# Output of a hybrid recurrent decoder step: the sample rows laid over all 128 partitions and stored by one transfer, the last two channel blocks squared on ScalarE

## The chip, the cores and the metric

The kernel runs on one core of a Trainium2 chip. The metric is the device time of one execution in microseconds (us). Five engines take part: TensorE (PE in the profile, with its weight loads as PEld), VectorE (DVE), ScalarE (ACT), GpSimd (POOL) and SyncE (SP), which here does nothing but issue transfers. The transfers themselves are carried by 16 DMA engines.

## The reference

A two-layer decoder trunk is run on two groups of tokens: one prompt of 256 tokens (with 16 learned meta tokens ahead of it) and 8 samples of 8 tokens each, all with 2048 channels in float32. Each layer is a recurrent mixer and then a gated convolutional feed-forward block. What the change touches is the very end, the last normalisation of `x` after the second feed-forward block:

```
def rmsnorm(x, g):
    xf = x.astype(F32)
    y = xf * lax.rsqrt(jnp.mean(xf * xf, axis=-1, keepdims=True) + EPS)
    return (y * g.astype(F32)).astype(x.dtype)
...
        x = x + mix
        x, fb = conv_ffn(x, f_conv[l], g_ffn[l], w_up[l], w_gate[l], conv_f_w[l], conv_f_b[l], w_down[l])
        n_f.append(fb)
    y = rmsnorm(x, g_final)
```

The outputs of this stage are `y_prompt` (256 tokens by 2048 channels) and `y_sample` (8 by 8 tokens by 2048 channels, 0.524 MB).

## The kernel before

**Layout.** `X` holds the residual stream with channels on the partitions: 16 blocks of 128 channels (`DC = 16`), each 128 partitions by `T = 336` token columns (16 meta, 256 prompt, 64 sample columns). All matrix products take weight tiles of 128 channels by up to 8 blocks; a tile is loaded by SP into `raw`, split by ACT into a rounded part `wh` (L511) and by DVE into a remainder `wl` (L1104), and TensorE makes three products of each block (L1698 to L1700). There are four slots for tiles (`RING = 4`).

**The last product** is the third part of the second layer's down projection (`PH["down12"]`), 8 bodies of two channel blocks. While body i is computed, `to_tokens` turns the two finished blocks of body i - 1 round so that tokens stand on the partitions: ACT scales a block of `X` by `g_final` into `yg` (L716), TensorE turns it in three windows of 128 tokens (L1992), and ACT copies the three windows from PSUM into `yo[128, 3, 2048]` (L719). The third window is the last 128 columns of `X`, so the 64 sample tokens stand on partitions 64 to 127 of `yo[:, 2, :]`, with all 2048 channels behind one another; its other half is not used.

**The last body** (`last_down`) computes the prompt columns of the last two channel blocks first. The 64 sample columns of these two blocks come after that, turned the other way round: they arrive in PSUM bank 7 with tokens on partitions 64 to 127 already (L2013 to L2016, `samples_of`), and the semaphore `late_done` tells that they are complete.

**The sums of squares.** POOL adds up the squares of the blocks in `ssq`; TensorE sums them over the channels with a column of ones (L2024, one product per window), DVE turns the sum into a mean and its reciprocal, ACT takes the root (`rs3`). For the samples the last two blocks are missing from this sum: DVE copies them from PSUM into `XL` (L1674), squares them (L1675), adds the squares up (L1676), adds that to the mean (L1677), takes the reciprocal (L1678), and multiplies `XL` by `g_final` into `yo` (L1680). ACT takes the root (L922).

**The stores.** `PIECES` cuts `yo` into six pieces (three windows, two halves of the channels). Each is scaled by the row's root mean square on DVE (L1662) or ACT (L918), and SP stores it when it is ready (L500): four pieces of the prompt, 128 partitions by 1024 channels, then two pieces of the samples, 64 partitions by 1024 channels each. The last instruction of the program waits for all stores.

Of the kernel before, what the change touches and what calls it, by code (L numbers as in the profile page):

```python
# [24 lines left out]
P = 128  # L25
# [145 lines left out]
def build(nc, a, o):  # L171
    PH, _ = plan()
    ctx = ExitStack()
    with ctx:
# [88 lines left out]
        yo, GF, XL, S2, s2 = union(at_h, ("yo", [P, 3, D]), ("GF", [P, 2 * P]), ("XL", [P, 2 * P]), ("S2", [P, 2 * P]), ("s2", [P, 1]))  # L263
# [59 lines left out]
        late_done, y_late, gf_in = sem("late_done"), sem("y_late"), sem("gf_in")  # L323
# [69 lines left out]
        PIECES = [(t, slice(64 if t == 2 else 0, P), slice(c, c + D // 2)) for t in (0, 1, 2) for c in (0, D // 2)]  # L393
# [50 lines left out]
        def _(e):  # L444
# [59 lines left out]
        def _(e):  # L504
# [205 lines left out]
            def to_tokens(ph, i, j):  # L710
# [6 lines left out]
                elif not (isinstance(i, int) and i == 0):  # L717
                    e.wait_ge(y_t, i * 2 + (r + 1))
                    sc.activation(yo[:, :, ds(i * (2 * P) + (r - 2) * P, P)], bank[2 + r][:, 0:3 * P].rearrange("p (t n) -> p t n", t=3), ACT.Copy) \  # L719
                        .then_inc(y_c, 1)  # L720

            def ffn(l, gnext):
                for p, (f0, n) in enumerate(PARTS):
# [27 lines left out]
                    def down(i):  # L751
                        for j in range(4):
# [3 lines left out]
                            if last and gnext is None:  # L756
                                to_tokens(ph, i, j)
# [9 lines left out]
                    if last:  # L767
# [9 lines left out]
                        with e.Fori(5, ph.bodies - (l == 1)) as i:  # L777
                            down(i)
# [119 lines left out]
            for j in range(2):  # L898
                to_tokens(ph, 7, j)
# [15 lines left out]
            def scaled(k):  # L915

                t, rowsl, cols = PIECES[k]
                sc.activation(yo[rowsl, t, cols], yo[rowsl, t, cols], ACT.Copy, scale=rs3[rowsl, t:t + 1]).then_inc(by_act, 1)  # L918
# [7 lines left out]
            e.wait_ge(out_dma, 16 * (STORES_A + 2 * STORES_F + STORES_C + 6))  # L926
# [1291 lines left out]
```

## Time and profile before

| | us |
|---|---|
| median of 3 runs | 2722.19 (2722.09 to 2722.59) |
| the profiled execution's own time | 2721.84 |
| its span, from the first to the last instruction | 2720.2 |
| TensorE busy | 2685.8 (99% of the span) |
| DVE busy | 1590.3 (58%) |
| ACT busy | 1177.6 (43%) |
| last product of TensorE begins | 2712.43 after the span's start |
| last store is issued | 2716.14 to 2716.74 |

All times inside the program are counted from the start of the span. The span is 1.6 us shorter than the profiled execution's time, and that time is 0.35 us under the median of the runs.

### The profile page before, as it was taken

To read this page: it belongs to the slowest core of one execution; us is meant where nothing else is said; L and a number is where in the kernel's file an instruction comes from. 1 tells how busy PE (TensorE), PEld (TensorE's weight loads), DVE (VectorE), ACT (ScalarE), POOL (GpSimd) and SP (SyncE) were. 2 spreads that over 40 slices of the span, in tenths; PEclk is the share of its full clock that TensorE was granted. 3 is DMA by queue.
4 is the path that set the end of the run, shared out by engine and by line. 5 is a ranking of instruction groups with operands and counts; after the bars stand their busy time and mean duration, and the time that the engine had idled before them with its cause. 6 is when DMAs were issued, how large, how long until landed. Compare 5 with 4: busy or idle time off the path is not lost.

```text
span 2720.2 us, 55644 instructions
## 1 busy us (share of the span) xinstructions
PE 2685.8 (99%) x20717; PEld 2643.4 (97%) x20717; DVE 1590.3 (58%) x2659; ACT 1177.6 (43%) x1534; POOL 446.4 (16%) x533
## 2 busy tenths in 40 slices
PE   8999999999999999999999998999999999999998
PEld 7999999999999999999999997999999999999998
DVE  7666666665554455665556657566554555455554
ACT  5554455333433343435554344544333344334444
POOL 2333333330000000070003571310000000000023
PEclk9999999999999999999999999999999999999999
DMA  6444444555544544445444531555555554555543
GB/s 174 143 136 134 138 139 128 160 152 147 146 136 145 145 143 143 133 140 145 140 143 141 150 99 46 149 145 151 147 147 149 152 147 142 150 156 147 147 141 120
DMA packets 738562, 383.12 MB, mean 141 GB/s; under 512 B 13480, under 2 KB 734740, under 8 KB 738484
## 3 DMA queue, kind: packets, MB, share of 16 engines
q1 hardware_dynamic: 723168, 368.03, 47.0%
q0 software_dynamic: 2560, 7.29, 1.1%
q10 hardware_dynamic: 12756, 6.69, 0.8%
q8 instruction: 58, 0.95, 0.2%
q14 instruction: 20, 0.16, 0.0%
HBM read 373.38 MB, written 8.57 MB: 140 GB/s over the span
## 4 chain that ended last, share of the span: by engine, by line
PE 96%; DVE 3%; ACT 0%; issue 0%; DMA 0%; SPq 0%; DVEq 0%; ACTq 0%
PE banks L1698 31%; PE banks L1699 30%; PE banks L1700 30%; PE banks L1764 0%; PE banks L1978 0%; DVE m L1556 0%; DVE m L1558 0%; DVE m L1557 0%; DVE wl L1104 0%; PE banks L2136 0%; DMA xin<-in_x_sample 0%; DVE h L1160 0%; PE banks L1861 0%; PE banks L1859 0%; PE banks L1992 0%
## 5 line engine op out<-in xcount | busy, mean ns | idle before, releaser
L1104 DVE TENSOR_TENSOR wl<-raw,wh 128x1024 fp32r<-128x1024 f32 x708 | 898.2, 1269 | 788.6 <-ACT wh L511 787.6
L1698 PE MATMUL banks<-h,wh 128*128 128x336 f32 (+2 forms) x3648 | 1156.8, 317 | 2.2 <-DVE wl L1155 2.2
L511 ACT ACTIVATE wh<-raw 128x1024 fp32r<-128x1024 f32 x708 | 749.0, 1058 | 919.7 <-PE banks L1700 896.7
L1699 PE MATMUL banks<-h,wh 128*128 128x336 f32 (+2 forms) x3648 | 1146.7, 314 | 0.0
L1700 PE MATMUL banks<-h,wl 128*128 128x336 f32 (+2 forms) x3648 | 1144.7, 314 | 0.0
L1698 PEld LDWEIGHTS banks<-h,wh 128*128 128x128 f32 x3648 | 686.0, 188 | 12.0 <-issue 7.9
L1699 PEld LDWEIGHTS banks<-h,wh 128*128 128x128 f32 x3648 | 686.0, 188 | 1.7
L1700 PEld LDWEIGHTS banks<-h,wl 128*128 128x128 f32 x3648 | 686.0, 188 | 0.0
L1698 PE MATMUL banks<-act,wh 128*128 128x336 f32 (+3 forms) x1872 | 588.0, 314 | 0.6 <-DVE act L1346 0.6
L1699 PE MATMUL banks<-act,wh 128*128 128x336 f32 (+3 forms) x1872 | 584.8, 312 | 0.0
L1700 PE MATMUL banks<-act,wl 128*128 128x336 f32 (+3 forms) x1872 | 584.3, 312 | 0.0
L1698 PEld LDWEIGHTS banks<-act,wh 128*128 128x128 f32 x1872 | 351.5, 188 | 1.8 <-DVE act L1346 1.2
L1699 PEld LDWEIGHTS banks<-act,wh 128*128 128x128 f32 x1872 | 351.8, 188 | 0.1
L1700 PEld LDWEIGHTS banks<-act,wl 128*128 128x128 f32 x1872 | 351.6, 188 | 0.0
L937 POOL TENSOR_TENSOR sq<-X 128x336 f32 x62 | 65.7, 1059 | 1275.4 <-DVE X L1357 1200.1
L734 ACT ACTIVATE CV<-UP,prm 128x352 f32<-128x352 f32 x86 | 58.7, 682 | 169.7 <-DVE UP L1474 169.7
L742 ACT ACTIVATE act<-AC 128x336 f32 (+1 forms) x86 | 41.7, 485 | 208.9 <-DVE AC L1490 208.9
L1357 DVE TENSOR_TENSOR X<-X,banks 128x336 f32 (+1 forms) x110 | 55.2, 502 | 89.3 <-PE banks L1700 89.2
L1025 POOL TENSOR_TENSOR tw<-AP 128x32 f32<-128x32 f32 x9 | 3.1, 346 | 565.0 <-DVE AP L1437 564.3
L938 POOL TENSOR_TENSOR ssq<-ssq,sq 128x336 f32<-128x336 f32 x62 | 90.6, 1462 | 4.9
L1493 DVE TENSOR_TENSOR act<-AC,act 128x336 f32 (+1 forms) x86 | 43.7, 508 | 69.5 <-ACT act L742 69.5
L1480 DVE SCALAR_TENSOR_TENSOR CV<-UP,prm,CV 128x352 f32<-128x352 f32 x86 | 50.2, 584 | 48.6 <-ACT CV L734 48.6
(408 smaller groups left out, 1667.4 us busy)
## 6 DMA issues: line engine op xcount, KB each, us to landing
raw<-in_w_up SPq DMA_DIRECT2D x172, 512.0 KB, 3.8
raw<-in_w_gate SPq DMA_DIRECT2D x172, 512.0 KB, 3.8
raw<-in_w_down SPq DMA_DIRECT2D x160, 448.0 KB, 3.6
raw<-in_w_in_e SPq DMA_DIRECT2D x96, 512.0 KB, 3.7
raw<-in_w_out_e SPq DMA_DIRECT2D x32, 512.0 KB, 3.9
raw<-in_w_down SPq DMA_DIRECT2D x32, 512.0 KB, 3.8
raw<-in_w_in_c SPq DMA_DIRECT2D x16, 512.0 KB, 3.9
raw<-in_w_glu_v SPq DMA_DIRECT2D x16, 512.0 KB, 3.8
```

The costliest lines, as they stand in the source:

```text
L511: sc.activation(wh[:, j % RING, :], raw[:, j % RING, :], ACT.Copy).then_inc(rounded, 1)
L734: sc.activation(CV[:, 0:UPW - 2], UP[:, 2:UPW], ACT.Identity, scale=dcol("conv_f_w", i, (l * 3 + 2) * FFC + f0), bias=dcol("conv_f_b", i, ...
L742: sc.activation(part(act, i, 0), AC[:], ACT.Copy).then_inc(act_hi, 1)
L937: st.then(gp.tensor_tensor(sq[:], xc, xc, ALU.mult))
L938: gp.tensor_tensor(ssq[:], ssq[:], sq[:], ALU.add).then_inc(ssq_added, 1)
L1104: v.tensor_tensor(wl[:, j % RING, :], raw[:, j % RING, :], wh[:, j % RING, :].bitcast(F32), ALU.subtract) \
L1357: v.tensor_tensor(one(X, c), one(X, c), bank[ph.bank(r) if b is None else b][:, 0:T], ALU.add).then_inc(evac, 1)
L1480: st.then(v.scalar_tensor_tensor(out=CV[:, 0:UPW - 2], in0=UP[:, 1:UPW - 1], scalar=w(i, 1), in1=CV[:, 0:UPW - 2], op0=ALU.mult, op1=ALU.add))
L1493: v.tensor_tensor(part(act, i, 1), AC[:], part(act, i, 0).bitcast(F32), ALU.subtract).then_inc(act_lo, 1)
L1698: pe.matmul(out, whi, hi, start=first and k == 0, stop=False)
L1699: pe.matmul(out, whi, lo, start=False, stop=False)
L1700: ins = pe.matmul(out, wlo, hi, start=False, stop=last and k == kn - 1)
```

## The change

The sample rows get both halves of the partitions: channels 0 to 1023 of the 64 tokens stand on partitions 0 to 63 of `yo[:, 2, 0:1024]`, channels 1024 to 2047 on partitions 64 to 127 of the same columns. Where ACT copied three windows with one instruction it now copies the two prompt windows with one and the sample window with a second. The root of the samples is needed on both halves, so TensorE makes the sum over the channels twice, once into each half (`both_halves`). The last two blocks' squares are made by ACT, straight from PSUM, with the sum over the columns as the instruction's second output (`s2`, zeroed by DVE beforehand); TensorE copies this sum to both halves by a product with columns of the identity. DVE's work on `XL` is gone but for one product with `g_final` that reads PSUM. The scaling of the sample rows is cut at channel column 320: ACT takes 320 columns of 128 partitions, DVE the other 704. The two stores of the samples become one, which waits for both.

```diff
-        PIECES = [(t, slice(64 if t == 2 else 0, P), slice(c, c + D // 2)) for t in (0, 1, 2) for c in (0, D // 2)]
+        HALF, LATE, ACT_COLS = D // 2, slice(64, P), 320
+        PIECES = [(t, slice(c, c + HALF)) for t in (0, 1) for c in (0, HALF)] + [(2, slice(ACT_COLS, HALF)), (2, slice(0, ACT_COLS))]
...
-            yp, ys = o["y_prompt"][0], o["y_sample"].rearrange("s t d -> (s t) d")
+            yp, ys = o["y_prompt"][0], o["y_sample"].rearrange("s t (g c) -> g (s t) c", g=2)
...
-            for done, n, k in ((by_dve, 1, 0), (by_act, 1, 2), (by_dve, 2, 1), (by_dve, 3, 3), (by_dve, 4, 4), (by_act, 2, 5)):
-                t, rowsl, cols = PIECES[k]
+            for done, n, k in ((by_dve, 1, 0), (by_act, 1, 2), (by_dve, 2, 1), (by_dve, 3, 3)):
+                t, cols = PIECES[k]
                 e.wait_ge(done, n)
-                e.dma_start(ys[:, cols] if t == 2 else yp[t * P:(t + 1) * P, cols], yo[rowsl, t, cols]).then_inc(out_dma, 16)
+                e.dma_start(yp[t * P:(t + 1) * P, cols], yo[:, t, cols]).then_inc(out_dma, 16)
+            e.wait_ge(by_dve, 4)
+            e.wait_ge(by_act, 2)
+            e.dma_start(ys, yo[:, 2, 0:HALF]).then_inc(out_dma, 16)
...
-                    sc.activation(yo[:, :, ds(i * (2 * P) + (r - 2) * P, P)], bank[2 + r][:, 0:3 * P].rearrange("p (t n) -> p t n", t=3), ACT.Copy) \
-                        .then_inc(y_c, 1)
+                    sc.activation(yo[:, 0:2, ds(i * (2 * P) + (r - 2) * P, P)], bank[2 + r][:, 0:2 * P].rearrange("p (t n) -> p t n", t=2), ACT.Copy)
+                    own = slice(64 * late, 64 * late + 64)
+                    sc.activation(yo[own, 2, ds(i * (2 * P) + ((r - 2) * P - HALF * late), P)], bank[2 + r][own, 2 * P:3 * P], ACT.Copy).then_inc(y_c, 1)
...
             scaled(2)
+            e.wait_ge(s2_zero, 1)
+            e.wait_ge(late_done, 1)
+            sc.activation(S2[LATE, :], bank[7][LATE, 0:2 * P], ACT.Square, accum_out=s2[LATE, 0:1]).then_inc(late_sq, 1)
             e.wait_ge(mean_inv, 2)
-            sc.activation(rs3[64:P, 2:3], rs3[64:P, 2:3], ACT.Sqrt).then_inc(root, 1)
+            sc.activation(rs3[:, 2:3], rs3[:, 2:3], ACT.Sqrt).then_inc(root, 1)
             e.wait_ge(root, 2)
-            e.wait_ge(y_late, 1)
             scaled(5)
...
-            late, early = slice(64, P), rs3[64:P, 2:3]
-            st.then(v.tensor_scalar(early, bank[6][late, 0:1], 1.0 / D, EPS, ALU.mult, ALU.add))
-            e.wait_ge(late_done, 1)
-            st.then(v.tensor_copy(XL[late, :], bank[7][late, 0:2 * P]))
-            st.then(v.tensor_tensor(S2[late, :], XL[late, :], XL[late, :], ALU.mult))
-            st.then(v.tensor_reduce(s2[late, :], S2[late, :], mybir.AxisListType.X, ALU.add))
-            st.then(v.scalar_tensor_tensor(out=early, in0=s2[late, :], scalar=1.0 / D, in1=early, op0=ALU.mult, op1=ALU.add))
-            v.reciprocal(early, early).then_inc(mean_inv, 1)
+            st.then(v.tensor_scalar(rs3[:, 2:3], bank[6][:, 0:1], 1.0 / D, EPS, ALU.mult, ALU.add))
             e.wait_ge(gf_in, 16)
-            v.tensor_tensor(yo[late, 2, D - 2 * P:D], XL[late, :], GF[late, :], ALU.mult).then_inc(y_late, 1)
+            e.wait_ge(late_sq, 1)
+            st.then(v.tensor_tensor(yo[LATE, 2, HALF - 2 * P:HALF], bank[7][LATE, 0:2 * P], GF[LATE, :], ALU.mult))
+            e.wait_ge(late_sums, 1)
+            st.then(v.scalar_tensor_tensor(out=rs3[:, 2:3], in0=bank[5][:, 1:2], scalar=1.0 / D, in1=rs3[:, 2:3], op0=ALU.mult, op1=ALU.add))
+            v.reciprocal(rs3[:, 2:3], rs3[:, 2:3]).then_inc(mean_inv, 1)
...
+            def both_halves(out, rows, column):
+
+                for g in range(2):
+                    ins = pe.matmul(out[64 * g:64 * g + 64], rows, column, start=True, stop=True)
+                return ins
...
-                for t in range(3):
-                    pe.matmul(bank[4 + t][:, 0:1], ssq[:, OUT_T[t]:OUT_T[t] + P], ones[:, 0:1], start=True, stop=t == 2)
+                for t in range(2):
+                    pe.matmul(bank[4 + t][:, 0:1], ssq[:, OUT_T[t]:OUT_T[t] + P], ones[:, 0:1], start=True, stop=False)
+                both_halves(bank[6][:, 0:1], ssq[:, TP:T], ones[:, 0:1])
...
                 samples_of(1, range(0, 7)).then_inc(late_done, 1)
+                e.wait_ge(late_sq, 1)
+                both_halves(bank[5][:, 1:2], ident[:, LATE], s2[:, 0:1]).then_inc(late_sums, 1)
```

The first place is the end of SP's queue, the stores. Before, in the program's order; the sizes are those of the destination, outermost first:

```order
L496 DMA GF<-in_g_final 64x256 [waits used]
L500 DMA out_y_prompt<-yo 128x1024 [waits by_dve]
L500 DMA out_y_prompt<-yo 128x1024 [waits by_act]
L500 DMA out_y_prompt<-yo 128x1024 [waits by_dve] x2
L500 DMA out_y_sample<-yo 64x1024 [waits by_dve]
L500 DMA out_y_sample<-yo 64x1024 [waits by_act]
```

And with the change:

```order
L497 DMA GF<-in_g_final 64x256 [waits used]
L501 DMA out_y_prompt<-yo 128x1024 [waits by_dve]
L501 DMA out_y_prompt<-yo 128x1024 [waits by_act]
L501 DMA out_y_prompt<-yo 128x1024 [waits by_dve] x2
L504 DMA out_y_sample<-yo 2x64x1024 [waits by_act,by_dve]
```

Two transfers of 64 rows became one, whose destination is written as 2 by 64 rows of 1024 elements: the two halves of the channels are the outermost step (1024 elements apart), the 64 tokens the next (2048 apart). Its source is 128 partitions of 1024 elements.

The second place is the end of DVE's queue, from the mean of the samples on (`rs` is `rs3`, `S` and `s` are `S2` and `s2`). Before:

```order
L1672 TENSOR_SCALAR rs_143<-banks 64x1
L1674 COPY XL<-banks 64x256 [waits late_done,dchain]
L1675 TENSOR_TENSOR S_139<-XL 64x256 [waits dchain]
L1676 TENSOR_REDUCE s_140<-S_139 64x1 [waits dchain]
L1677 SCALAR_TENSOR_TENSOR rs_143<-s_140,rs_143 64x1 [waits dchain]
L1678 RECIPROCAL rs_143<-rs_143 64x1 [waits dchain]
L1680 TENSOR_TENSOR yo<-XL,GF 64x256 [waits gf_in]
L1662 TENSOR_SCALAR yo<-yo,rs_143 64x1024 [waits root]
```

And with the change:

```order
L1679 TENSOR_SCALAR rs_142<-banks 128x1
L1682 TENSOR_TENSOR yo<-banks,GF 64x256 [waits late_sq,gf_in,dchain]
L1684 SCALAR_TENSOR_TENSOR rs_142<-banks,rs_142 128x1 [waits late_sums,dchain]
L1685 RECIPROCAL rs_142<-rs_142 128x1 [waits dchain]
L1670 TENSOR_SCALAR yo<-yo,rs_142 128x704 [waits root]
```

The copy, the square and the sum over columns left DVE; in their place DVE waits for ACT (`late_sq`) and then for TensorE (`late_sums`). The scaling has twice the partitions and 704 columns in place of 1024.

## Rows read from the trace of the kernel before

**Rows 1.** The page: the span, busy time by engine, the last chain by engine.

```profile
span 2720.2 us, 55644 instructions
...
PE 2685.8 (99%) x20717; PEld 2643.4 (97%) x20717; DVE 1590.3 (58%) x2659; ACT 1177.6 (43%) x1534; POOL 446.4 (16%) x533
...
PE 96%; DVE 3%; ACT 0%; issue 0%; DMA 0%; SPq 0%; DVEq 0%; ACTq 0%
```

**Rows 2.** Timeline of TensorE's end: start us, us, engine, line, operation.

```profile
2707.84 0.58 PE L2027 MATMUL banks<-ones,sql 128*128 128x1 f32 x4
...
2712.43 0.28 PE L2016 MATMUL banks<-wl,act 128*128 128x256 f32 x1
```

**Rows 3.** Timeline of DVE's end, same columns; idle time before in brackets.

```profile
2712.82 0.43 DVE L1674 COPY XL<-banks 64x256 f32<-64x256 f32 x1 [1.30 <-PE banks L2016]
2713.28 0.42 DVE L1675 TENSOR_TENSOR S<-XL 64x256 f32<-64x256 f32 x1
2713.73 0.42 DVE L1676 TENSOR_REDUCE s<-S 64x1 f32<-64x256 f32 x1
2714.18 0.15 DVE L1677 SCALAR_TENSOR_TENSOR rs<-s,rs 64x1 f32<-64x1 f32 x1
2714.37 0.16 DVE L1678 RECIPROCAL rs<-rs 64x1 f32<-64x1 f32 x1
2714.45 0.41 DVE L1680 TENSOR_TENSOR yo<-XL,GF 64x256 f32<-64x256 f32 x1
2714.80 0.75 DVE L1662 TENSOR_SCALAR yo<-yo,rs 64x1024 f32<-64x1024 f32 x1
```

**Rows 4.** Timeline of ACT's end.

```profile
2714.57 0.20 ACT L922 ACTIVATE rs<-rs 64x1 f32<-64x1 f32 x1 [4.17 <-DVE rs L1678]
2714.95 1.14 ACT L918 ACTIVATE yo<-yo,rs 64x1024 f32<-64x1024 f32 x1 [0.19 <-DVE yo L1680]
```

**Rows 5.** Timeline of SP's queue: the stores as issued.

```profile
2710.03 2.92 SPq L500 DMA_DIRECT2D out_y_prompt<-yo  x4
2715.58 1.16 SPq L500 DMA_DIRECT2D out_y_sample<-yo  x2
```

**Rows 6.** Windows: start:end, us, engines' busy time, clock, share of 16 DMA engines, GB/s.

```profile
18.00:20.00 2.00, 1.75 (x7) 1.12 (x8) 2.00 (x6) 2.00 (x4) 0.00 (x0) 0.50 1.20 291
22.30:23.20 0.90, 0.31 (x1) 0.34 (x2) 0.90 (x3) 0.90 (x4) 0.00 (x0) 0.50 0.14 42
2710.03:2710.80 0.77, 0.77 (x9) 0.77 (x8) 0.77 (x2) 0.37 (x1) 0.00 (x0) 1.00 0.00 0
2710.90:2715.90 5.00, 1.81 (x16) 1.60 (x14) 3.19 (x9) 1.15 (x2) 0.00 (x0) 1.00 1.02 406
2716.20:2716.60 0.40, 0.00 (x0) 0.00 (x0) 0.00 (x0) 0.00 (x0) 0.00 (x0) 1.00 0.00 0
2716.90:2719.20 2.30, 0.00 (x0) 0.00 (x0) 0.00 (x0) 0.00 (x0) 0.00 (x0) 0.65 0.96 203
2719.30:2720.20 0.90, 0.00 (x0) 0.00 (x0) 0.00 (x0) 0.00 (x0) 0.00 (x0) 0.50 0.01 0
```

**Rows 7.** DMA issues, 19 to 23.2 us: count, KB each.

```profile
rows<-in_conv_f_w SPq DMA_DIRECT2D x3, 43.0 KB
rows<-in_conv_f_b SPq DMA_DIRECT2D x1, 43.0 KB
```

**Rows 8.** ACT's groups, 2610 to 2720 us (last: 0 to 20): count, busy us, mean ns.

```profile
L719 ACT ACTIVATE yo<-banks 128x384 f32 x10 | 4.7, 473 | 0.0
L690 ACT ACTIVATE orow<-banks 128x128 f32<-128x128 f32 x6 | 1.2, 266 | 0.0
L908 ACT ACTIVATE yo<-banks 128x256 f32<-128x256 f32 x2 | 0.8, 383 | 1.6 <-PE banks L1992 1.6
...
L547 ACT ACTIVATION_READ_ACCUMULATOR sqj<-xin 128x1 f32 x4 | 0.8, 199 | 0.0
```

**Rows 9.** ACT's waits, 2610 to 2703 us: total us, times, longest us.

```profile
ACT wh L511 <- PE banks L1700: 43.1, 25, 2.0
```

More of the change, by code:

```diff
@@ L708, in _, with to_tokens @@
                 wout(i)
-            def to_tokens(ph, i, j):
+            def to_tokens(ph, i, j, late):
                 r = j % 2
@@ L749, in ffn, with down @@
                     last = p == len(PARTS) - 1
-                    def down(i):
+                    def down(i, late=False):
                         for j in range(4):
@@ L756, in down @@
                             if last and gnext is None:
-                                to_tokens(ph, i, j)
+                                to_tokens(ph, i, j, late)
                             if l == 0 and p == 1 and isinstance(i, int):
@@ L915, in scaled @@
             def scaled(k):
-                t, rowsl, cols = PIECES[k]
-                sc.activation(yo[rowsl, t, cols], yo[rowsl, t, cols], ACT.Copy, scale=rs3[rowsl, t:t + 1]).then_inc(by_act, 1)
+                t, cols = PIECES[k]
+                sc.activation(yo[:, t, cols], yo[:, t, cols], ACT.Copy, scale=rs3[:, t:t + 1]).then_inc(by_act, 1)
             scaled(2)
+            e.wait_ge(s2_zero, 1)
+            e.wait_ge(late_done, 1)
+            sc.activation(S2[LATE, :], bank[7][LATE, 0:2 * P], ACT.Square, accum_out=s2[LATE, 0:1]).then_inc(late_sq, 1)
             e.wait_ge(mean_inv, 2)
-            sc.activation(rs3[64:P, 2:3], rs3[64:P, 2:3], ACT.Sqrt).then_inc(root, 1)
+            sc.activation(rs3[:, 2:3], rs3[:, 2:3], ACT.Sqrt).then_inc(root, 1)
             e.wait_ge(root, 2)
-            e.wait_ge(y_late, 1)
             scaled(5)
-            e.wait_ge(out_dma, 16 * (STORES_A + 2 * STORES_F + STORES_C + 6))
+            e.wait_ge(out_dma, 16 * (STORES_A + 2 * STORES_F + STORES_C + 5))
             e.wait_ge(s_out, 32 * HEADS + 16)
@@ L1985, in tables, with to_tokens @@
                 ins.then_inc(bx_used, 1)
-            def to_tokens(i, r, windows=3):
+            def to_tokens(i, r, samples=None):
                 e.wait_ge(yg_done, i * 2 + (r - 1))
                 e.wait_ge(y_c, i * 2 + (r - 1))
-                for t, t0 in enumerate(OUT_T[0:windows]):
+                for t, t0 in enumerate(OUT_T[0:2]):
                     ins = pe.transpose(bank[2 + r][:, t * P:(t + 1) * P], yg[:, r, t0:t0 + P], ident[:])
+                if samples == "late":
+                    ins = pe.transpose(bank[2 + r][:, 2 * P:3 * P], yg[:, r, OUT_T[2]:T], ident[:])
+                elif samples == "early":
+                    ins = pe.transpose(bank[2 + r][0:T - TP, 2 * P:3 * P], yg[:, r, TP:T], ident[:])
                 ins.then_inc(y_t, 1)
+            def both_halves(out, rows, column):
+                for g in range(2):
+                    ins = pe.matmul(out[64 * g:64 * g + 64], rows, column, start=True, stop=True)
+                return ins
             def last_down(ph, n):
@@ L2003, in last_down @@
                     if j < 2:
-                        to_tokens(i, j)
+                        to_tokens(i, j, "late")
                 e.wait_ge(nc_c, 3 + 2 * 7)
@@ L2058, in ffn, with down @@
                     ph = PH[f"down{l}{p}"]
-                    def down(i):
+                    def down(i, samples="early"):
                         for j in range(4):
@@ L2070, in down @@
                             if l == 1 and p == len(PARTS) - 1 and j < 2 and not (isinstance(i, int) and i == 0):
-                                to_tokens(i, j)
+                                to_tokens(i, j, samples)
                     if p < len(PARTS) - 1:
@@ L2088, in ffn @@
                         with e.Fori(5, ph.bodies - l) as i:
-                            down(i)
+                            down(i, "late")
                         if l == 1:
```

17 lines of the change are left out of this document (9 added, 8 removed).

## The prediction

> **What bounds the kernel now.** I read the page first: the reader should see that TensorE is busy for 2685.8 of 2720.2 us and carries 96% of the chain that ended last [rows 1]. Nothing in the change takes work from the long part, so its time can only come from, or go into, the end. There I read the timelines engine by engine. TensorE's last product starts at 2712.43 and takes 0.28 us, so 2712.71 is the last moment at which TensorE is the bound [rows 2]. From there to 2720.2 are 7.5 us of tail, in three pieces.
>
> First, DVE's chain on the late channels: copy, square, sum, mean, reciprocal, from 2712.82 to 2714.53 [rows 3]. Then ACT's root to 2714.77 and the two scalings, DVE's to 2715.55 and ACT's, which waited 0.19 us for DVE's last product, to 2716.09 [rows 3, 4]. Last, the stores: two issues of the samples from 2715.58 to 2716.74 [rows 5], their bytes, and 0.9 us at the end in which nothing moves [rows 6].
>
> The windows say what limits those bytes. The prompt's stores, 128 partitions of 4 KB rows, move at 406 GB/s with all 16 DMA engines busy (share 1.02). The samples', 64 partitions with the same 4 KB rows, keep the engines as busy (0.96) and move only 203 GB/s [rows 6]: 0.524 MB take 2.6 us, from about 2716.7 to 2719.3. This is what the new layout is aimed at.
>
> **The change, part by part.**
>
> *Loops of the last product.* ACT's eviction of three windows, 0.473 us, becomes one of two windows and one of 64 by 128. Their nearest rows are 0.383 (128x256) and 0.266 (128x128) [rows 8], so each eviction grows by 0.18 us, 14 of them by 2.5 us. I cost this at nothing: in that stretch ACT stood idle before its weight tiles 25 times for 43.1 us, 1.7 each, until TensorE released a slot [rows 9]. Without that cover it would cost up to 2.5 us. The window turned for the samples is 64 columns instead of 128 and can't be dearer.
>
> *Sums before the late products.* `both_halves` replaces one product of a single column by two of half the width. Such a product is recorded as two passes, and four passes took 0.58 us [rows 2]: two more passes are 0.29 us if width doesn't matter, nothing if half the width takes half the time. I take 0.1.
>
> *The chain after TensorE.* Removed: copy, square and sum, that is 2712.82 to 2714.15 [rows 3]. Added: ACT's square from PSUM, 0.38 us as an eviction of 256 columns, plus 0.20 to read the accumulator [rows 8]; a hand-over to TensorE of 0.1 (DVE's copy began 0.11 after TensorE's end); four passes, 0.58 [rows 2]. From 2712.92 this gives 2713.50, 2713.60, 2714.18, so DVE's mean starts near 2714.25 where it started at 2714.18. No gain here, bounds 0.3 either way. Mean and reciprocal take 0.35 as before, the root ends near 2714.85. DVE's product with `g_final` runs beside TensorE's passes; it no longer stands in front of ACT's scaling. The square needs no second table load: in the new order ACT loads a table before the first root and none after it.
>
> *The scalings.* DVE has 704 of 1024 columns: 0.75 x 0.69 = 0.52, to 2715.4. ACT has 320: between 0.36 (1.14 x 0.31, if there is no fixed part) and 0.49 (0.20, the length of a one column root, as the fixed part, and 0.94/1024 x 320 = 0.29); 0.45 gives 2715.35 [rows 3, 4]. So the one store is issued near 2715.45, 0.7 us before the second issue of now.
>
> *The bytes.* This decides. From the issue to the first bytes it takes 0.8 to 1.2 us (issue at 2710.03, nothing moved until 2710.80, full rate from 2710.90; for the samples issue at 2715.58 and nothing until 2716.60), and the prompt's last bytes leave the queues at about 2716.1 [rows 5, 6]. So they start between 2716.2 and 2716.6; I take 2716.4.
>
> How fast they go depends on how many of the 16 engines get a share. Transfers of 128 and 64 rows fill all 16 [rows 6]. But the trace also has four loads of 86 rows of 512 bytes, one after another on SP's queue [rows 7]. While they drain, 42 GB/s move and the share is 0.14, that is 2.2 engines' worth, against 291 GB/s and 1.20 with weight tiles made of the same 512 byte rows [rows 6]. Per engine it is 21 GB/s against 18, so these loads were not slow, they were on two engines. 128 and 64 can be cut into 16 equal shares; 86 = 2 x 43 can be cut into 2 and no more up to 16. The outermost step of the new store's destination counts 2 (2x64x1024 in SP's order). If the cut is made at the outermost step on both sides, as I read these rows, 128 partitions against 2 halves leave two shares: two engines.
>
> The Trainium skill has the same as a rule, and it speaks against this change. "DMA: Bandwidth & Descriptors", section "Why a DMA increments its semaphore by 16 and not by 1", says the number of engines is the largest up to 16 that divides the slowest dimension larger than one on both sides, as the instruction carries it. The trace agrees for 86 rows (2.2 engines' worth); no row has sides that differ.
>
> Two engines at the prompt's rate for the same 4 KB rows, 406/16 = 25.4 GB/s each, move 0.524 MB in 10.3 us. If an engine with fewer neighbours gains as the 86 row loads did, 21/18.2 = 1.15 times, it is 8.95 us. I take 10.0, near the rows of the same size. Then 2716.4 + 10.0 + 0.9 = 2727.3, against 2720.2: **+7.1 us**. The lower bound is 2716.2 + 8.95 + 0.9 = 2726.05, +5.9; the upper 2716.6 + 10.3 + 0.9 + 0.2 for TensorE's passes = 2728.0, +7.8.
>
> The profiled execution was 0.35 us under the median of the runs, so I put the difference on the median: 2722.19 + 7.1 = 2729.3 us.
>
> **The rivals.**
>
> *Sixteen engines (not slower).* If the cut looks at the whole list of rows, 128 on either side, and not at the outermost count, the store runs like the prompt's: 0.524 MB at 406 GB/s is 1.3 us, 2716.4 + 1.3 + 0.9 = 2718.6, -1.6 us, or 2720.6. For it speaks that 64 partitions moved at half of what 128 did with the engines equally busy [rows 6], so the second half of the partitions does bring rate. It decides from eight shares on: at 203 GB/s the result would be -0.3. Against it: the 86 row loads, whose rows could have been dealt out one by one and were not.
>
> The Trainium skill, "SBUF — State Buffer", section "Door 1: The DMA port swizzle (why `[64,N]` ≈ `[32,N]`)", gives the reason for the halved rate: partitions 64 to 127 reach only 8 of 16 ports. The trace agrees (203 against 406 GB/s).
>
> *Two engines, but inside what a measurement tells.* 0.2% of the time, 5.4 us, is about what a measurement of this kernel can tell from no change. Two engines end below it only under 8.6 us of bytes, 30 GB/s each, or if the store is issued much earlier than I have it. Time near 2727.2. No row shows a rate per engine above 25.4 GB/s.
>
> *The loop's evictions.* If ACT's longer evictions did delay weight tiles, up to 2.5 us come on top of sixteen engines, near 2723. Against it stand the 43.1 us of idle time [rows 9].
>
> **How the numbers follow.** Two engines as summed 0.72, own range 2727.7 to 2730.2 (the bounds, and 0.2 for the spread of the runs). Sixteen engines 0.21. Two engines within 0.2% 0.04. Loops 0.03. So slower by over 0.2% 0.72; within 0.2% 0.27 (all rivals); faster by over 0.2%, which would need 5.4 us out of a tail of 7.5, 0.01. The forecast alone holds less than 8 in 10, so the range reaches to the sixteen engine case: 2720.2 to 2730.2.
>
> **What would show it.** In the changed profile: the store's issue near 2715.45; then a stretch of 9 to 10 us with a DMA share near 0.13 and about 50 GB/s, and the span's end near 2727. DVE's mean near 2714.25, with ACT's square of about 0.4 and an accumulator read of 0.2 ahead of it. TensorE's start of its last late product moves by 0.1 to 0.3. The forecast is wrong if that stretch shows a share near 1 for about 1.3 us: then the outermost count does not set the engines.

## The result and the profile after

The changed kernel takes 2730.86 us (median of 7 runs, 2730.16 to 2734.26) against 2722.19 us before (7 runs, 2721.72 to 2723.05): a ratio of 1.0031, 95% interval 1.0022 to 1.0041, or 8.67 us more. Its profiled execution took 2730.16 us with a span of 2728.5, 8.3 more than the span before [rows 1]. The forecast was 2729.3 with a range of 2720.2 to 2730.2, so the median lies 0.7 us above the range: the direction and the mechanism came out as forecast, and one term of the sum was too small.

The page of the changed kernel, in the order of [rows 1]:

```profile
span 2728.5 us, 55681 instructions
PE 2686.7 (98%) x20723; PEld 2643.8 (97%) x20723; DVE 1587.8 (58%) x2657; ACT 1179.5 (43%) x1550; POOL 445.6 (16%) x533
```

TensorE's busy time moved by 0.9 us; the rest is in the tail. Four timelines follow, which answer to [rows 2 to 5], in the same columns. TensorE's end:

```profile
2712.27 0.28 PE L2031 MATMUL banks<-wl,act 128*128 128x256 f32 x1
2713.29 0.28 PE L2007 MATMUL banks<-s,ident 128*64 128x1 f32 x4 [0.74 <-ACT S L928]
```

ACT's end:

```profile
2712.65 0.38 ACT L928 ACTIVATE S<-banks 64x256 f32<-64x256 f32 x1 [2.41 <-PE banks L2031]
2713.04 0.20 ACT L928 ACTIVATION_READ_ACCUMULATOR S<-banks 64x1 f32 x1
2714.22 0.20 ACT L930 ACTIVATE rs<-rs 128x1 f32<-128x1 f32 x1 [0.98 <-DVE rs L1685]
2714.45 0.56 ACT L923 ACTIVATE yo<-yo,rs 128x320 f32<-128x320 f32 x1
```

DVE's end:

```profile
2713.36 0.43 DVE L1682 TENSOR_TENSOR yo<-banks,GF 64x256 f32<-64x256 f32 x1 [2.14 <-ACT S L928]
2713.83 0.16 DVE L1684 SCALAR_TENSOR_TENSOR rs<-banks,rs 128x1 f32<-128x1 f32 x1
2714.02 0.16 DVE L1685 RECIPROCAL rs<-rs 128x1 f32<-128x1 f32 x1
2714.45 0.59 DVE L1670 TENSOR_SCALAR yo<-yo,rs 128x704 f32<-128x704 f32 x1 [0.27 <-ACT rs L930]
```

SP's queue, the stores:

```profile
2709.87 2.92 SPq L501 DMA_DIRECT2D out_y_prompt<-yo  x4
2715.09 0.65 SPq L504 DMA_DIRECT2D out_y_sample<-yo  x1
```

The chain is all there: TensorE's last late product, ACT's square and its accumulator, TensorE's passes on the sums, DVE's mean and reciprocal, ACT's root, both scalings side by side, and one issue at 2715.09, 5.22 us after the prompt's first. Before, the first of two issues came 5.55 us after it [rows 5]. So up to here the change gained 0.3 us. What came after is in the windows (start:end, length, five engines' busy time, clock, share of the 16 DMA engines, GB/s), the answer to [rows 6]:

```profile
2710.90:2715.90 5.00, 1.93 (x18) 1.64 (x17) 1.66 (x6) 1.34 (x4) 0.00 (x0) 1.00 1.01 405
2716.40:2721.40 5.00, 0.00 (x0) 0.00 (x0) 0.00 (x0) 0.00 (x0) 0.00 (x0) 0.50 0.13 39
2722.00:2727.00 5.00, 0.00 (x0) 0.00 (x0) 0.00 (x0) 0.00 (x0) 0.00 (x0) 0.50 0.13 53
2727.80:2728.50 0.70, 0.00 (x0) 0.00 (x0) 0.00 (x0) 0.00 (x0) 0.00 (x0) 0.50 0.00 0
```

While the prompt's stores drain nothing has changed: 405 GB/s at a share of 1.01. Then the samples' store has the queues to itself and the share falls to 0.13, which is 2 of 16 engines. Read the second and the third row against each other: the same share, but 39 GB/s in the first 5 us and 53 later. The engines were as busy and moved less. The DMA view of 2715.9 to 2728.5 us, cut in 40 slices of 0.315 us, shows where the bytes begin and end, and that the missing ones are missing in single slices:

```profile
GB/s 39 26 39 39 13 52 39 0 52 52 0 39 52 52 52 52 52 52 52 52 52 52 52 52 52 52 52 52 52 52 52 52 52 52 52 52 52 13 0 0
```

The first row starts at 2716.37 and the last ends at 2727.74, 11.4 us for 0.524 MB. A slice at 0 is one in which no row started because the last was still under way. In the trace's packets an ordinary 4 KB row takes 0.16 us, and on both engines at nearly the same moment single rows take 0.44 to 0.59 us, near 1.9, 2.9 and 3.9 us after the issue (and about 0.3 us near 1.6 and 4.9). These are called slow rows below. Their cost by the windows: 5 x (1 - 39/53) = 1.3 us.

### The profile page after: what moved, and what is told of

Read it like the earlier page. It is cut to its first block, busy times and chain, and to the rows that moved or that the text cites. A ratio compares the mean times of both kernels' runs of the same rounds, so it can differ in the third digit from the quotient of the medians.

```text
span 2728.5 us, 55681 instructions
## 1 busy us (share of the span) xinstructions
PE 2686.7 (98%) x20723; PEld 2643.8 (97%) x20723; DVE 1587.8 (58%) x2657; ACT 1179.5 (43%) x1550; POOL 445.6 (16%) x533
## 4 chain that ended last, share of the span: by engine, by line
PE 95%; DVE 3%; ACT 0%; issue 0%; DMA 0%; SPq 0%; DVEq 0%; ACTq 0%
PE banks L1703 31%; PE banks L1704 30%; PE banks L1705 30%; PE banks L1769 0%; PE banks L1983 0%; DVE m L1563 0%; DVE m L1565 0%; DVE m L1564 0%; DVE wl L1111 0%; DVE h L1167 0%; DMA xin<-in_x_sample 0%; PE banks L1866 0%; PE banks L1864 0%; DVE X L1166 0%; PE banks L1774 0%
```

## The experiments

The time before the tail differs by up to 5 us from one execution to the next on the chips of the experiments, in all kernels alike (the kernel before took 2721.3 to 2726.6 there). Experiments are therefore compared first by their **tail**, from the issue of the prompt's first store to the span's end, both from one profile, and by the ratio to the kernel before on the same chip where there is one. The tail is 10.14 us before (2710.03 to 2720.16) and 18.62 after (2709.87 to 2728.48), a difference of 8.48. In the table a pair is a store whose destination is written as 2 by 64 rows. The runs e10 to e14, which are not in it, ran once each, and of them only the profile is read.

| run | what it is | tail, us | against before | ratio, 95% interval |
|---|---|---|---|---|
| before | two stores of 64 rows | 10.14 | | |
| after | one store, destination 2x64 | 18.62 | +8.48 | 1.0031 [1.0022, 1.0041] |
| e1 | after, two stores | 9.38 | -0.76 | 1.0000 [0.9991, 1.0009] |
| e2 | after, two stores, two queues | 9.37 | -0.77 | 0.9997 [0.9988, 1.0006] |
| e3 | before, square by ACT | 9.49 | -0.65 | 0.9997 [0.9988, 1.0006] |
| e4 | before, destinations 4x16 | 14.72 | +4.58 | 1.0016 [1.0007, 1.0025] |
| e8 | before, destinations 8x8 | 11.23 | +1.09 | 1.0003 [0.9993, 1.0012] |
| e15 | after, destination 128 rows | 9.24 | -0.90 | 0.9996 [0.9987, 1.0006] |
| e5 | after, unchanged | 18.61 | +8.47 | 1.0033 [1.0021, 1.0046] |
| e7 | after, rows of 2 KB | 19.07 | +8.93 | 1.0035 [1.0022, 1.0047] |
| e6 | after, a second pair behind | 28.56 | +18.42 | 1.0070 [1.0053, 1.0086] |
| e9 | after, a pair ahead | 27.28 | +17.14 | 1.0058 [1.0035, 1.0081] |

### Which part of the change costs the time

The theory is that the destination's outermost step, which counts 2, leaves two engines. The rivals are the layout itself, the square on ACT and the longer evictions. **e1** keeps all of the change but the single store:

```diff
-            e.dma_start(ys, yo[:, 2, 0:HALF]).then_inc(out_dma, 16)
+            for g in range(2):
+                e.dma_start(ys[g], yo[64 * g:64 * g + 64, 2, 0:HALF]).then_inc(out_dma, 16)
```

> The changed kernel, but with the samples stored by two transfers of 64 rows by 1024 channels, one from each half of the partitions, on the same queue. Layout, ACT's square and the issue's place stay. Theory A (the destination's outermost count of 2 leaves two DMA engines): each transfer has 64 rows outermost, so all 16 engines share it; 0.524 MB at the 203 GB/s that 64 partitions had take 2.6 us from about 2716.3, the span ends near 2719.8, the time is near 2721.8 us (0.4 under before). Rival B (the layout itself, or 4 KB halves of the same output rows written side by side, is slow): the time stays near 2731.

The loss was gone, tail 9.38. The window of the samples' bytes, from the first row to the last:

```profile
2720.90:2723.10 2.20, 0.00 (x0) 0.00 (x0) 0.00 (x0) 0.00 (x0) 0.00 (x0) 0.62 0.91 238
```

238 GB/s where the one store had 39 to 53, with the same source, the same bytes and the same 4 KB rows. The bytes took 2.20 us; before, two stores from one half of the partitions took 2.65 (2716.76 to 2719.40), so 0.45 of the 0.76 us lie in the bytes and the rest in the earlier issue. So neither the layout nor the evictions nor the chain holds the 8.5 us. **e2** issues the second half from ACT's queue instead, after waits for both scalings:

```diff
-            e.dma_start(ys, yo[:, 2, 0:HALF]).then_inc(out_dma, 16)            # SP
+            e.dma_start(ys[0], yo[0:64, 2, 0:HALF]).then_inc(out_dma, 16)      # SP
...
+            e.wait_ge(by_act, 2)                                               # ACT
+            e.wait_ge(by_dve, 4)
+            e.dma_start(o["y_sample"].rearrange("s t (g c) -> g (s t) c", g=2)[1], yo[64:P, 2, 0:HALF]).then_inc(out_dma, 16)
```

> As e1_two_halves, but the upper half's transfer is issued by ACT on its own queue, so that both halves of the partitions can be read at once. Theory A with a limit per half of the partitions: both together reach up to 406 GB/s, 1.3 us of bytes, the span ends near 2718.5 and the time is near 2720.5 (1.6 under before). If the two transfers take turns all the same, 203 GB/s and near 2721.8. Rival B: near 2731.

The tail of 9.37 is e1's. The two issues lie 0.34 us apart, and yet the bytes took 2.20 us as in e1, 238 GB/s: two transfers of 64 partitions, one from each half, did not add up to the 405 GB/s of one from 128. These runs do not show why. **e3** does the other part alone, in the kernel before: ACT squares the late channels from PSUM, layout and stores stay.

```diff
-            st.then(v.tensor_copy(XL[late, :], bank[7][late, 0:2 * P]))
-            st.then(v.tensor_tensor(S2[late, :], XL[late, :], XL[late, :], ALU.mult))
-            st.then(v.tensor_reduce(s2[late, :], S2[late, :], mybir.AxisListType.X, ALU.add))
+            e.wait_ge(late_sq, 1)
...
+            sc.activation(S2[64:P, :], bank[7][64:P, 0:2 * P], ACT.Square, accum_out=s2[64:P, 0:1]).then_inc(late_sq, 1)   # ACT
```

> The kernel before with one part of the change alone: the last two channel blocks squared by ACT from PSUM with the sum as second output, DVE's copy, square and sum gone; layout and the two stores as before. No TensorE step is needed. ACT's square and read 0.6 us in place of 1.33 us of DVE: mean at 2713.45 for 2714.18, the second store issued near 2715.45 for 2716.14. Theory A (the loss is the transfer's alone): 0.6 us under before, near 2721.6. Rival C (part of the loss is the new chain through ACT): at or above 2722.2.

The tail fell by 0.65 us. TensorE ended at 2713.38 there and DVE's mean started at 2714.18, 0.80 later, where it was 1.47 before (2712.71 to 2714.18 in [rows 2, 3]). The sign is that of a gain, but it is too small for the times, whose interval reaches from -0.12% to +0.06%; and what this kernel spends outside its span, which the tail leaves out, is 2.0 us where the kernel before spends 1.7.

### Whether the outermost count sets the engines

**e4** and **e8** take the kernel before, with its two stores of 64 rows, and write only the destination with another outermost count (in e8 `b=8`):

```diff
-                e.dma_start(ys[:, cols] if t == 2 else ...
+                e.dma_start(ys.rearrange("(a b) d -> b a d", b=4)[:, :, cols] if t == 2 else ...
```

> The kernel before, its two sample stores written to the destination as 4 by 16 rows with the outermost step a single row: the sample rows land in another order in the output, nothing else differs. Theory A: the outermost count of 4 leaves four engines, 4 x 25.4 = 102 GB/s, 5.2 us of bytes from 2716.7 in place of 2.6: the time is near 2724.8 (2.6 over before). Rival B (the layout, not the count): no change, 2722.2. Rival D (any destination in three steps goes to two engines): near 2729.6.

> The kernel before with its two sample stores written as 8 by 8 rows, the outermost step a single row (the sample rows land in another order in the output). Theory A: eight engines. At 25.4 GB/s each that is the 203 GB/s that 64 partitions had anyway, 2.6 us and no change; if pairs of engines meet at the same part of the partitions, as the sixteen do before (0.31 us a row for 0.16), half of that, 5.2 us and 2.6 over before. Rival D (any destination in three steps goes to few engines, whatever the count): as with 4 outermost, 4.6 us over before or more.

**e15** takes the changed kernel and gives its one store 128 rows in the order of memory:

```diff
-            e.dma_start(ys, yo[:, 2, 0:HALF]).then_inc(out_dma, 16)
+            e.dma_start(o["y_sample"].rearrange("s t (g c) -> (s t g) c", g=2), yo[:, 2, 0:HALF]).then_inc(out_dma, 16)
```

> The changed kernel, but the samples' one store goes to 128 half rows in their order in memory, so that its destination counts 128 on its outermost step (the half rows of the samples land in other places). Same source, same bytes, same 4 KB rows. If the outermost count of the destination sets the engines: 16 engines, 0.524 MB at the 405 GB/s of the prompt's stores is 1.3 us, from issue to first byte 1.3 and 0.8 at the end, so a tail of 5.22 + 1.3 + 1.3 + 0.8 = 8.6 us against 10.14 before and 18.62 in the changed kernel; a ratio of about 0.9994. If one transfer from both halves of the partitions is slow by itself: 18.6 again.

Windows in the samples' bytes, of e4 (the first 4 us, then a later stretch), of e8 and of e15:

```profile
2718.80:2722.80 4.00, 0.00 (x0) 0.00 (x0) 0.00 (x0) 0.00 (x0) 0.00 (x0) 0.50 0.23 63
2722.50:2724.50 2.00, 0.00 (x0) 0.00 (x0) 0.00 (x0) 0.00 (x0) 0.00 (x0) 0.50 0.26 107
```

```profile
2720.50:2722.90 2.40, 0.00 (x0) 0.00 (x0) 0.00 (x0) 0.00 (x0) 0.00 (x0) 0.50 0.49 167
```

```profile
2716.80:2718.10 1.30, 0.00 (x0) 0.00 (x0) 0.00 (x0) 0.00 (x0) 0.00 (x0) 1.00 1.00 391
```

Shares of 0.13, 0.26, 0.49 and 1.00 are 2, 4, 8 and 16 engines, for outermost counts of 2, 4, 8 and 128, with the same bytes and rows of 4 KB throughout. With 2 and 4 the steady rate is 26.5 to 26.8 GB/s for each engine (53/2, 107/4). e15 also answers to the rival of sixteen engines: one store from both halves of the partitions does run at the prompt's rate, if its destination can be dealt out. Its tail was 9.24 and not the 8.6 expected. The DMA view of 2716.8 to 2720 us, in slices of 0.08 us, shows why:

```profile
GB/s 461 359 512 307 461 307 461 307 461 307 461 307 410 358 461 358 154 52 0 51 0 51 0 51 0 51 51 0 51 0 0 0 0 0 0 0 0 0 0 0
q14 instruction: 1, 0.01, 2.0%
```

A single transfer of 8 KB on another queue, which the view names instruction, began at 2717.00 and took 1.03 us. The eight rows of one engine came only after it, one behind the other, and ended at 2719.27, 1.0 us after those of the other fifteen.

In e4 the first window is again the poorer one, so slow rows are there with four engines too (0.45 to 0.97 us in its packets). Its bytes took 7.1 us, where 107 GB/s make 4.9: the tail rose by 4.6 us where 2.6 were expected, and 2.2 of it are the slow rows. e8, for which no change or 2.6 us had been expected, lost 1.09: its bytes took 3.6 us against 2.65 before.

### Where the slow rows come from

The forecast of 10.0 us for the bytes lacks 1.4. Are the slow rows an accident, the length of a row, something of each transfer, what the prompt's 2.1 MB leave behind, or something of the start? **e5** is the changed kernel once more, **e7** cuts the store into two of 2 KB rows:

```diff
-            e.dma_start(ys, yo[:, 2, 0:HALF]).then_inc(out_dma, 16)
+            for c in (0, HALF // 2):
+                e.dma_start(ys[:, :, c:c + HALF // 2], yo[:, 2, c:c + HALF // 2]).then_inc(out_dma, 16)
```

**e6** moves the prompt's piece 3 behind the samples' store and writes it to 2x64 rows too, so that a second transfer of two engines waits behind the first; **e9** writes piece 3 so and leaves it ahead, where it queues behind three stores of 16 engines:

```diff
+            e.dma_start(yp[P:2 * P, HALF:D].rearrange("(a b) c -> b a c", b=2), yo[:, 1, HALF:D]).then_inc(out_dma, 16)
```

> The changed kernel as it is, for a second trace. In the first one the sample store's bytes took 11.4 us where 64 rows of 4 KB per engine at the 0.155 us of the undisturbed rows make 9.95; four gaps of 0.1 to 0.4 us, on both engines at once, stood in the first 3.8 us. Theory S1 (the gaps belong to the start of a transfer on few engines): the same gaps at the same distance from the transfer's start, again 11.4 us. Theory S3 (chance from outside the kernel): other gaps or none, between 10 and 14 us. Time near 8.7 us over before either way.

> The changed kernel with one of the four prompt stores moved behind the sample store and written as 2 by 64 rows too (every second row first, so that these prompt rows land in another order in the output). Theory A: both transfers run on two engines one after the other, 128 rows of 4 KB per engine, 19.9 us without gaps; the time is 18 us over before. S1: a stretch with gaps at the start of each transfer, 22.8 us of bytes in all. S2 (the gaps belong to the moment in which the other engines finish): gaps in the first 4 us alone, 21.3 us. S3: gaps anywhere or none.

> The changed kernel with the sample store cut by columns into two transfers of 2 by 64 rows of 512 channels. Theory A: both have 2 outermost and go to two engines; the bytes are the same, 0.524 MB, and take 10 to 11.5 us: the time is 8 to 9 us over before. If each row had a fixed cost that made up half of the 0.155 us, 15 us of bytes and 13 us over before. S1 would put gaps at the start of both transfers.

> The changed kernel with the fourth prompt store written as 2 by 64 rows (every second row first, so that these rows land in another order in the output) and left in its place, ahead of the sample store. It is issued while three prompt stores, some 3 us of work, still stand in the queues. Theory S4 (the gaps come while the rows of a transfer on few engines are still being put into queues that are empty): its rows are there when the engines reach them, so few or no gaps in either transfer, 19.9 to 20.3 us for the two, and 27 to 27.4 us from the first prompt store's issue to the span's end. Rival S5 (the gaps come whenever two engines begin to work alone): the gaps of 1.4 us stand at the start of the first one, 21.3 us, and 28.4 us from the first issue to the end, as in e6_second_pair (28.56).

e5 had the slow rows at the same distances from its issue (1.9, 2.8 and 3.9 us), bytes of 11.37 us again and a tail of 18.61, so they are no accident. In e7 they came in the first of the two transfers alone, and later rows of 2 KB moved at 51 GB/s, so the length of a row is not it. e6 and e9 by windows (of e6 the first transfer's first 5 us and next 5, then the second transfer; of e9 the burst, the first pair transfer as the burst ends, its next 3 us, and the second):

```profile
2719.50:2724.50 5.00, 0.00 (x0) 0.00 (x0) 0.00 (x0) 0.00 (x0) 0.00 (x0) 0.50 0.13 39
2725.00:2730.00 5.00, 0.00 (x0) 0.00 (x0) 0.00 (x0) 0.00 (x0) 0.00 (x0) 0.50 0.13 52
2731.00:2740.00 9.00, 0.00 (x0) 0.00 (x0) 0.00 (x0) 0.00 (x0) 0.00 (x0) 0.50 0.13 53
```

```profile
2712.00:2715.00 3.00, 1.25 (x13) 0.95 (x11) 0.88 (x4) 0.91 (x4) 0.00 (x0) 1.00 1.02 404
2715.00:2718.00 3.00, 0.00 (x0) 0.00 (x0) 0.45 (x1) 0.43 (x1) 0.00 (x0) 0.53 0.13 33
2718.00:2721.00 3.00, 0.00 (x0) 0.00 (x0) 0.00 (x0) 0.00 (x0) 0.00 (x0) 0.50 0.13 51
2727.00:2736.00 9.00, 0.00 (x0) 0.00 (x0) 0.00 (x0) 0.00 (x0) 0.00 (x0) 0.50 0.13 53
```

In both, a transfer that follows another on the same two engines runs at 53 GB/s from its beginning, and in e6 it adds 9.94 us to the tail (28.56 - 18.62): slow rows don't belong to each transfer. In e9 the tail of 27.28 is near what the theory without slow rows expected, but the windows say otherwise: 33 GB/s as the two engines were left alone, in a transfer that had queued behind stores of 16 engines. The tail is short because the first pair's issue was hidden behind the burst, not because the rows were quick. Here the tail would have misled.

That left the prompt's stores as a cause (S6) or the start (S7). **e10** puts the samples' store ahead of the prompt's with a wait between, **e11** puts a wait between the prompt's stores and the samples' (shown is e10, where the prompt's stores follow):

```diff
+            e.dma_start(ys, yo[:, 2, 0:HALF]).then_inc(out_dma, 16)
+            e.wait_ge(out_dma, 16)          # e10; in e11: e.wait_ge(out_dma, 64), ahead of the samples' store
```

> The samples' one store is issued before every store of the prompt, on empty queues, and the prompt's four stores wait until it has landed. What is asked is the rate of the store's first 5 us after its first byte. In the changed kernel they moved 39 GB/s and the later ones 53, both at a share of 0.13. S6 (the slow rows are what the 2.1 MB of the prompt, written just before at 405 GB/s, leave behind): no such burst now precedes, so 51 to 53 GB/s from the first byte on, the bytes take 10.0 us, and from the issue of this store to the last store's end it is about 11.9 + 8.0 = 19.9 us. S7 (the slow rows come with the start of a transfer on two engines while the others are idle): 39 GB/s again, 11.4 us, and about 21.3.

> The changed kernel, but the samples' store is issued when the prompt's four stores have landed, some 2 us later than before. S6 (left behind by the prompt's burst): the burst lies 2 us further back, so about half of the slow rows or none remain, 46 to 53 GB/s in the first 5 us after the first byte. S7 (with the start): 39 GB/s, with slow rows 1.9 to 4.8 us after the issue as in the changed kernel, and a tail (first prompt issue to the end) of about 20.6 us.

Both edits missed their aim: stores earlier in the program had brought `out_dma` past those counts, so nothing waited. e11 was the changed kernel again, with a tail of 18.63. In e10 the two engines carried rows of the samples among the prompt's until the other 14 had finished, and then went on alone at 48 GB/s for 3 us and 53 after: that costs 3 x (1 - 48/53) = 0.3 us, not 1.3. **e12** and **e13** are the same two edits with the counts that hold (`16 * (STORES_A + 2 * STORES_F + STORES_C + 1)`, and `+ 4`):

> As the run with the samples' store first, but its wait now holds: the count that the prompt's stores waited for there had been reached by stores earlier in the program, so they ran beside it. Now the store of two engines runs on empty queues with nothing written just before, and the prompt follows when it has landed. S6 (the slow rows are what the prompt's burst leaves behind): 51 to 53 GB/s from the first byte on, bytes in 10.0 us, from its issue to the span's end about 19.7 us. S7 (they come with two engines starting alone): 39 GB/s in the first 5 us, bytes in 11.4 us, about 21.1 us to the end.

> The changed kernel with the samples' store held until the prompt's four have landed, with the count that makes this wait hold. Its issue then comes about 2 us later than in the changed kernel, its first byte some 2 us after the prompt's last instead of 0.3. S6: fewer slow rows, 46 to 53 GB/s in the first 5 us, a tail of 19.3 to 20.3 us. S7: 39 GB/s, slow rows 1.9 to 4.8 us after the issue, a tail of about 20.6 us.

Windows of e12, from its first byte on, and of e13 (its first row lies in the pause between the prompt's last byte and the samples' first):

```profile
2720.60:2725.60 5.00, 0.00 (x0) 0.00 (x0) 0.00 (x0) 0.00 (x0) 0.00 (x0) 0.55 0.13 39
2725.50:2730.50 5.00, 0.00 (x0) 0.00 (x0) 0.00 (x0) 0.00 (x0) 0.00 (x0) 0.50 0.13 53
```

```profile
2717.70:2718.80 1.10, 0.00 (x0) 0.00 (x0) 0.00 (x0) 0.00 (x0) 0.00 (x0) 0.50 0.00 0
2719.10:2724.10 5.00, 0.00 (x0) 0.00 (x0) 0.00 (x0) 0.00 (x0) 0.00 (x0) 0.50 0.13 39
2724.50:2729.50 5.00, 0.00 (x0) 0.00 (x0) 0.00 (x0) 0.00 (x0) 0.00 (x0) 0.50 0.13 53
```

With nothing written just before (e12) the first 5 us are as poor as ever, and with a pause (e13) unchanged. The bytes took 11.28 and 11.30 us, S7's figure and not S6's 10.0, so S6 falls; so does S2, since in e12 no other engines had just finished. The tails, 19.86 us from the store's issue in e12 and 19.91 in e13, lie nearer to S6's figures than to S7's, because both sums rest on my estimates of the parts around these bytes. In e13 the issue came 1.4 us later than in the changed kernel, where 2 were put in. The rates and the bytes are measured directly, and they decide. **e14** is e6 with a wait, so that the second pair starts on empty queues, some 13 us after the last compute instruction:

```diff
+            e.wait_ge(out_dma, 16 * (STORES_A + 2 * STORES_F + STORES_C + 4))
             e.dma_start(yp[P:2 * P, HALF:D].rearrange("(a b) c -> b a c", b=2), yo[:, 1, HALF:D]).then_inc(out_dma, 16)
```

> As the run with a second transfer of two engines (the prompt's piece 3 written as 2x64 rows, those rows of the prompt in another order), but the second is issued only when the first, the samples' store, has landed, so that the queues stand empty for about 2 us in between and the cores' engines have been at rest for over 15 us. Slow rows in the first 4 to 5 us of a store by two engines were seen on queues empty before it (39 GB/s), and not in the transfer that was queued behind another. S8 (they come with each start from empty queues): 39 GB/s in the second's first 5 us too, bytes 11.4 us, a tail near 32 us. S9 (they come once, when the core's engines have just gone to rest): 52 GB/s from the second's first byte on, bytes 10.0 us, a tail near 30.6 us.

```profile
2719.50:2724.50 5.00, 0.00 (x0) 0.00 (x0) 0.00 (x0) 0.00 (x0) 0.00 (x0) 0.55 0.13 39
2724.80:2729.80 5.00, 0.00 (x0) 0.00 (x0) 0.00 (x0) 0.00 (x0) 0.00 (x0) 0.50 0.13 52
2732.40:2737.40 5.00, 0.00 (x0) 0.00 (x0) 0.00 (x0) 0.00 (x0) 0.00 (x0) 0.50 0.13 39
2737.70:2742.70 5.00, 0.00 (x0) 0.00 (x0) 0.00 (x0) 0.00 (x0) 0.00 (x0) 0.50 0.13 53
```

39 and 52, then 39 and 53: the second start has its slow rows like the first, of 0.44, 0.59 and 0.45 us at 1.8, 2.7 and 3.8 us after its issue, against 0.44, 0.58 and 0.48 at 1.9, 2.8 and 3.9 in the first. They come with each start of two engines from empty queues (S8), whatever the compute engines have just done. The tail, 31.36 us, lies between the two sums. What in a start makes them is open: e9 and e10 have some without empty queues, where the two engines went on alone after a burst, so not all of them need an empty queue.

## Why the prediction was right in kind and short in size

**Loops of the last product: held.** ACT's groups show the split eviction as 374 + 264 ns where it was 473 [rows 8], 14 times, or 2.3 us (2.5 forecast). ACT's idle time before its weight tiles shrank with it, from 43.1 [rows 9] to 41.5 us in the same stretch, and the same view for TensorE lists no wait in either kernel:

```profile
L723 ACT ACTIVATE yo<-banks 128x256 f32<-128x256 f32 x4 | 1.5, 374 | 3.4 <-PE banks L1999 3.4
L725 ACT ACTIVATE yo<-banks 64x128 f32<-64x128 f32 x4 | 1.1, 264 | 0.0
```

```profile
ACT wh L515 <- PE banks L1705: 41.5, 25, 2.0
```

**The sums before the late products: as small as put in.** Counted from the first product of the sums, TensorE's last late product starts 5.26 us later where it was 5.18, so it moved by 0.08 us (0.1 put in, 0.1 to 0.3 in the signs). The tails above begin after these sums and leave this out. Before and after:

```profile
2707.25 0.72 PE L2024 MATMUL banks<-ones,ssq 128*128 128x1 f32 x6
2707.01 0.50 PE L2039 MATMUL banks<-ones,ssq 128*128 128x1 f32 x4
```

**The chain after TensorE: shorter than forecast.** The four passes of half width took 0.28 us where I put 0.58 from a full-width row [rows 2]. This is not half the time for each pass. The groups, before and after, have means of 250 and 207 ns:

```profile
L2027 PE MATMUL banks<-ones,sql 128*128 128x1 f32 x4 | 0.6, 250 | 0.0
L2007 PE MATMUL banks<-s,ident 128*64 128x1 f32 x4 | 0.3, 207 | 0.7 <-ACT S L928 0.7
```

In the trace's records the full-width passes start 0.11 us after one another; the half-width ones start in twos, 0.007 us apart, and the next two 0.08 us later. The mean started at 2713.83, not 2714.25, though some of that saving was lost in DVE's queue, where the mean stood behind the product with `g_final` until 2713.79; I had put that product beside TensorE's passes and no more. From the start of TensorE's last late product to the mean it is 1.56 us against 1.75 before.

**The scalings.** 0.59 and 0.56 us where 0.52 and 0.45 were forecast: I gave the columns too much of the time and the fixed part too little. The issue still came at 2715.09, 0.36 us before the forecast; 0.16 of that is this execution's prompt stores coming earlier by as much.

**The first bytes: held, by luck.** 2716.37 against 2716.4. The bytes began 1.28 us after the issue, where 0.95 had been put in, so the earlier issue gained nothing: two errors of about 0.35 us cancelled.

**The number of engines: held, and shown.** e15 changes the destination alone, with the same source, bytes and length of rows, and moves the share from 2 sixteenths to 16; e4 and e8, at 4 and 8, lie between, and e1 loses nothing with a count of 64. The Trainium skill, "DMA: Bandwidth & Descriptors", section "Why a DMA increments its semaphore by 16 and not by 1", has it so for both sides together. The prediction's trace had no row with unequal sides; now the changed kernel (128 against 2, two engines), e4 (64 against 4, four) and e8 (64 against 8, eight) agree with it, and so does e15 (128 against 128, 16 engines).

**The bytes: the step that failed.** "Two engines at the prompt's rate [...] I take 10.0" was 11.4. Each engine's rate in the steady part was right: 53/2 = 26.5 GB/s, between the 25.4 and the 29.3 (0.524 MB in 8.95 us) of my bounds. What I took for granted is that this rate holds from the first row. For 16 engines it does: the window that I read it from opens with the burst's first byte [rows 6], and its first 1.5 us, in the kernel before, are as good as the rest.

```profile
2710.90:2712.40 1.50, 1.50 (x15) 1.50 (x14) 0.59 (x2) 0.00 (x0) 0.00 (x0) 1.00 1.01 410
```

In the packets no row of that burst, 512 of them, took more than 0.19 us. For two engines it does not hold: the first 5 us moved 39 GB/s, which adds 1.3 to 1.4 us. The upper bound, 10.3, was a rate too, so no bound of mine covered such a start. What makes the slow rows stays open.

So the span: 2716.37 + 11.37 + 0.74 = 2728.5 where the sum had 2716.4 + 10.0 + 0.9 = 2727.3. That is 1.2 of the 1.6 us by which the median missed the forecast; the other 0.4 is the difference between medians (8.67) and profiled spans (8.3), within the interval of the ratio (6.0 to 11.2 us). With 11.4 for the bytes the prediction's own sum gives 2730.7, close to the measured 2730.86.

Two sums on the side are off by a few tenths, and nothing hangs on them: the lower end of the forecast's own range is 2727.9 (2722.19 + 5.9 - 0.2), not 2727.7, and by its own terms two engines stay inside 5.4 us under 8.3 us of bytes, not 8.6.

## What to carry to other kernels

Before two transfers are made into one, count the outermost step of both sides as the instruction will carry it: what the new layout and the shorter chain gain together (0.8 us of the tail in e1) is small against a destination that can only be dealt to two engines (11.4 us instead of 2.2 for the same bytes). Where the order of the output asks for a small outermost count, two transfers of 64 rows each (e1) are better than one of 2x64. And a rate read from a burst of 16 engines, even from its first row on, is not the rate of a short transfer on few: add the start.

None of the kernels that keep the output's order measurably beats the kernel before; e1 and e2 have the shortest tail of them, by 0.8 us. A single store that keeps the order would need tokens and halves interleaved over the partitions, as e15's destination does; its tail of 9.24 us, 1.0 of it the one late engine, says that its store would gain at least what e1's do. That layout was not tried, and what it would cost on the way to the partitions is not known.

## What the runs showed of the hardware

- Two DMA engines that start on empty queues move 37 to 39 GB/s in their first 5 us and 51 to 53 after, at the same busy share (after, e5 to e7, e12 to e14). With rows of 4 KB, single ones take 0.4 to 0.7 us instead of 0.16, near 1.9, 2.8 and 3.9 us after the issue (after, e5, e12 to e14). A transfer that queued behind another of two engines has none (e6, e7, the second of e9); one that queued behind stores of 16 engines had some when the others had finished (the first of e9, 33 GB/s). A start of 16 engines has none (no row over 0.19 us before).
- From the issue of a store to its first byte it took 0.87 us with 128 rows (the prompt's first store, before), 1.18 with 64 (before) and 1.28 with 2 by 64 rows (after, e5, e12).
- Two stores of 64 partitions, one from each half, moved 0.524 MB in 2.20 us, on one queue (e1) and on two, 0.34 us apart (e2); two from the same half took 2.65 (before). One store of the 128 partitions moved 391 GB/s (e15).
- Four matmul passes of 64 columns of weights took 0.28 us (after), four of 128 took 0.58 [rows 2]: each takes 0.21 us against 0.25, but those of 64 start in twos, 0.007 us apart, and those of 128 one by one, 0.11 us apart.
